# Three raw weight buffers instead of four, and three for the high parts instead of two, in a two-layer encoder step

## Chip, cores and metric

The kernel runs on one core of one Trainium2 chip. The metric is the device time of one execution in microseconds (us). Before the change it is 2569.72 us in the median of 3 runs (2569.0 to 2570.57).

## The reference, cut to what matters

One inference step of two encoder layers over 256 new frames of one stream and 32 frames of another that has 512 cached frames; D_MODEL is 2048. All arithmetic is in float32:

```
h = rms_norm(x, attn_norm[i])
y, state = mixer_i(h, ...)          # h @ w_in, attention of two kinds, concat @ w_out
x = x + y
x = x + square(relu(rms_norm(x, mlp_norm[i]) @ w_up[i])) @ w_down[i]
```

Layer 0's mixer holds a sparse attention with top-k selection (A) and a forgetting attention (B), layer 1's a stick-breaking attention (C) and a chunk-band attention (D). The outputs are x of both groups and the new keys, values and gates. Nearly all matmul work is the product of the 288 columns of x (or of the hidden units) with 188 full groups of weights and one narrow one.

## The kernel before, in words

**Work and tiles.** Activations stand transposed, 128 features on the partitions and T = 288 frames along the row. The weights of both layers are one stream `w` in memory, in the order of use: NG = 189 groups of 256 output features, each of CH = 4 chunks. A chunk is 128 partitions x 1024 floats (512 KB): CK = 4 tiles of the contraction times GF = 2 tiles of outputs of 128 x 128. That makes 756 chunks.

**Three products for one.** Each float32 chunk is split in two parts. ScalarE copies it from `raw` to `w_high` in the shorter format fp32r (the high part, `high`, L815 to L820). VectorE subtracts: `w_low` = `raw` - `w_high` (the low part, `low`, L1176 to L1181). TensorE adds three products into PSUM, high x high (L396, in the output projection L355), high x low (L397, L356) and low x high (L398, L357): 24 matmuls for a chunk. The narrow group `G_SMALL` (80 outputs, chunks 32 to 35) has one output tile, so 12.

**Buffers and gates.** `raw` has four places, chunk c in place c % 4; `w_high` and `w_low` have two each, c % 2. SyncE fills `raw` (L312 to L327): the first four chunks at once, with three x tiles between them on its queue, then in a loop over the groups, each refill waiting until the low part of chunk c-4 is there (L325, `low_ready` >= c-3). ScalarE's `high` waits for its raw chunk (`landed`) and for TensorE's release of chunk c-2 (`chunk_used` >= c-1, L819). VectorE's `low` waits for the high part (L1177) and for the same release (L1179). TensorE waits for the low part (L347, L383) and counts `chunk_used` up at a chunk's last matmul.

**Order around it.** Every engine's program is written out by hand, one after the other; only SyncE loops. In the groups of the projections and the MLP, ScalarE's `body` (L849) does the high parts of chunks 2 and 3 of a group and of 0 and 1 of the next, then the squares or gains of that group; VectorE's `before` (L1183) does low parts 2, 3 and the next 0, waits for the group's last matmul, evacuates PSUM (L1202, L1239 and L1241, L1246 and L1249, L1265), then does the next 1. Beside the B and D input projections and the first half of each output projection the attention is computed in windows, one chunk of weights and one slice of attention work each (`chunks_beside` L863, `phase_beside` L1309 and L436, `out_beside` L1341): ScalarE first does older exponentials of the window (L942, L943, L946, L1066), then the high part of the chunk two ahead, then the window's other work (norms L901 and L904, relu L1005, softplus L1053 to L1057, copies L956, L971). VectorE first normalizes (L1416 to L1422, L1615, L1618), evacuates if a group ends (L1326, L1338), then does the low part of the chunk two ahead, then scores and selections (L1383, L1396 to L1406, L1453 to L1479, L1589, L1599 to L1606, L1430). POOL adds masks (L1756) and issues its own loads of cached keys and values of 1 MB each (L1713 to L1717).

Of the kernel before, what the change touches and what calls it, by code (L numbers as in the profile page):

```python
# [7 lines left out]
ALU = mybir.AluOpType  # L8
ACT = mybir.ActivationFunctionType
AX = mybir.AxisListType  # L10
F32 = mybir.dt.float32
F32R = mybir.dt.float32r


P = 128
# [23 lines left out]
CH = KT // CK  # L39
CW = CK * GF * P  # L40
QUARTERS = 4
IN_A, SMALL_G, IN_B, OUT_G, QG = 8, 1, 12, 8, 16
G_INA = 0
G_SMALL = G_INA + IN_A
# [2 lines left out]
G_MLP0 = G_OUT0 + OUT_G  # L47
G_INC = G_MLP0 + QUARTERS * QG
G_IND = G_INC + IN_B
G_OUT1 = G_IND + IN_B  # L50
G_MLP1 = G_OUT1 + OUT_G
NG = G_MLP1 + QUARTERS * QG

# [83 lines left out]
def build(nc, ins, outs):  # L137
    with ExitStack() as ctx:
        def sb(name, shape, dt=F32):
            return ctx.enter_context(nc.sbuf_tensor(name, shape, dt))  # L140
# [3 lines left out]
        def sem(name):  # L144
            if name not in sems:
                sems[name] = ctx.enter_context(nc.semaphore(name))
            return sems[name]


        raw = sb("raw", [P, CH, CW])  # L150
        w_high = sb("w_high", [P, 2, CW], F32R)
        w_low = sb("w_low", [P, 2, CW], F32R)

        resid = sb("resid", [P, KT, T])
# [102 lines left out]
        for ph in PH:  # L257
            n = PH[ph]["nkv"]
            m = 2 if ph == "A" else 4
            at, k_at, v_at = {"A": (1280, 2048, 3072), "B": (4096, 1280, 7168), "C": (1280, 4352, 6400),  # L260
                              "D": (4096, 1280, 7168)}[ph]
# [25 lines left out]
        block = ctx.enter_context(nc.Block())  # L287


        landed = [sem(f"raw_landed{i}") for i in range(CH)]  # L290
        x_landed = [sem(f"x_landed{i}") for i in range(CH)]

        START_ORDER = ((1, 2, 6), (2, 6, 8), (3, 8, 8))
# [1 line left out]
        high_ready, low_ready, chunk_used = sem("high_ready"), sem("low_ready"), sem("chunk_used")  # L295
# [16 lines left out]
        @block.sync  # L312
        def _(sp):
            w = ins["w"]
            sp.dma_start(raw[:, 0, 0:CW // 2], w[0, :, 0:CW // 2]).then_inc(sem("raw_half"), 16)
            sp.dma_start(raw[:, 0, CW // 2:CW], w[0, :, CW // 2:CW]).then_inc(landed[0], 16)
            for kk in range(1, CH):

                sp.dma_start(raw[:, kk, :], w[kk, :, :]).then_inc(landed[kk], 16)
                sp.dma_start(resid[:, CK * kk:CK * kk + CK, :], ins["x"][:, CK * kk:CK * kk + CK, :])\  # L320
                  .then_inc(x_landed[kk], 16)
            with sp.Fori(1, NG) as n:
                for kk in range(CH):

                    sp.wait_ge(low_ready, n * CH + (kk - 3))  # L325
                    sp.dma_start(raw[:, kk, :], w[bass.ds(n * CH + kk, 1), :, :].rearrange("a p c -> p (a c)"))\
                      .then_inc(landed[kk], 16)  # L327


        @block.tensor  # L330
        def _(pe):
# [3 lines left out]
            def HID(k):  # L335
                return hid(True, k)[:, 0, :], hid(False, k)[:, 0, :]

            def out_pair(base, lead, half, j, before, window=None):

                e = base + lead + OUT_G * half + j  # L340
                pe.wait_ge(evacuated, e - 1)
                for i in range(HALF_CH):
                    c = base * CH + (OUT_G * half + j) * HALF_CH + i
                    if j == 0:

                        pe.wait_ge(hid_low_ready, before - 1 + i)
                    pe.wait_ge(low_ready, c + 1)  # L347
                    for k2 in range(CK):
                        k = 8 * half + CK * i + k2
                        high, low = HID(k)  # L350
                        for f in range(GF):
                            at = (k2 * GF + f) * P
                            out = ps[:, 2 * (e % 2) + f, 0:T]
                            wh = w_high[:, c % 2, at:at + P]
                            pe.matmul(out, wh, high, start=k % 8 == 0, stop=False)  # L355
                            pe.matmul(out, wh, low, start=False, stop=False)  # L356
                            last = pe.matmul(out, w_low[:, c % 2, at:at + P], high, start=False, stop=k % 8 == 7)  # L357
                    last.then_inc(chunk_used, 1)
                    if window is not None:
                        window(HALF_CH * j + i)  # L360
# [8 lines left out]
            def group(n, odd, moving, tiles=GF, rows=P, ready=None, apart=False, lead=0, window=None):  # L369

                if not isinstance(n, int) or n >= 2:
                    pe.wait_ge(evacuated, n - 1 + lead)
                for kk in range(CH):
                    halved = n == G_INA and kk == 0
                    if halved:
                        pe.wait_ge(x_low_ready, 1)
                        pe.wait_ge(sem("half_low"), 1)
                    else:  # L380
                        if ready is not None:
                            pe.wait_ge(ready[0], ready[1] + ready[2](kk))
                        pe.wait_ge(low_ready, n * CH + kk + 1)  # L383
                    for k2 in range(CK):
                        if halved and k2 == CK // 2:
                            pe.wait_ge(x_low_ready, 2)
                            pe.wait_ge(low_ready, 1)
                        k = kk * CK + k2
                        high, low = moving(k)
                        for f in range(tiles):  # L390
                            at = (k2 * GF + f) * P
                            out = ps[0:rows, 2 * odd + f, 0:T]
                            wh = w_high[:, kk % 2, at:at + rows]
                            end = k == KT - 1
                            out_low = ps[0:rows, 4 + 2 * odd + f, 0:T] if apart else out
                            pe.matmul(out, wh, high, start=k == 0, stop=end and apart)  # L396
                            pe.matmul(out_low, wh, low, start=k == 0 and apart, stop=False)  # L397
                            last = pe.matmul(out_low, w_low[:, kk % 2, at:at + rows], high,  # L398
                                             start=False, stop=end)
                    last.then_inc(chunk_used, 1)  # L400
                    if window is not None:
                        window(kk)
# [40 lines left out]
            def mlp(base, name, lead, i_norm):  # L443
                def quarter(q, first=False):
                    for j in range(8):
                        if first and j == 0:
                            group(base, base % 2, X, lead=lead, ready=x_tiles(i_norm), window=sum_after(i_norm, 1))
                        else:
                            group(base + q * QG + j, (base + j) % 2, X, lead=lead)
                    for j in range(8):  # L450

                        ready = (hid_low_ready, hid_at[name] + q * 8, lambda kk: 2 * (kk + 1)) if j == 0 else None
                        group(base + q * QG + 8 + j, (base + j) % 2, HID, ready=ready, lead=lead)
                quarter(0, first=True)
                for q in range(1, QUARTERS):
                    quarter(q)
# [351 lines left out]
        def _(act):  # L808
# [4 lines left out]
            nc.scalar.preload_act_table_set("natural_log_exp_and_others")  # L813

            def high(n, kk):  # L815
                act.wait_ge(landed[kk], (n + 1) * 16)
                if not isinstance(n, int) or n * CH + kk >= 2:

                    act.wait_ge(chunk_used, n * CH + (kk - 1))  # L819
                act.copy(w_high[:, kk % 2, :], raw[:, kk, :]).then_inc(high_ready, 1)  # L820

            def square_high(j, at):
                act.wait_ge(squared, at + 1)
# [34 lines left out]
            def plain(base, count, i_norm):  # L858
                body(base, i_norm=i_norm)
                for i in range(1, count):  # L860
                    body(base + i)
# [290 lines left out]
            mlp_quarter(G_MLP0, E_OUT0, 0, 0, i_norm=1)  # L1152
            for q in range(1, QUARTERS - 1):
                mlp_quarter(G_MLP0, E_OUT0, 0, q)
            mlp_quarter(G_MLP0, E_OUT0, 0, QUARTERS - 1, gain=2)
            plain(G_INC, IN_B, 2)
# [3 lines left out]
            mlp_quarter(G_MLP1, E_OUT1, 1, 0, i_norm=3)  # L1160
            for q in range(1, QUARTERS - 1):
                mlp_quarter(G_MLP1, E_OUT1, 1, q)
# [4 lines left out]
        def _(dve):  # L1167
# [6 lines left out]
                dve.wait_ge(sem("dve_chain"), chain[0])  # L1174

            def low(n, kk):  # L1176
                dve.wait_ge(high_ready, n * CH + kk + 1)  # L1177
                if not isinstance(n, int) or n * CH + kk >= 2:
                    dve.wait_ge(chunk_used, n * CH + (kk - 1))  # L1179
                dve.tensor_tensor(w_low[:, kk % 2, :], raw[:, kk, :], w_high[:, kk % 2, :].bitcast(F32), ALU.subtract)\  # L1180
                   .then_inc(low_ready, 1)  # L1181

            def before(n, last=False, i_norm=None):  # L1183
# [814 lines left out]
```

## Time and profile before

| What | us |
|---|---|
| median of 3 runs | 2569.72 |
| the profiled execution | 2569.38 |
| its span, first to last instruction | 2567.6 |
| TensorE busy (matmuls) | 2537.4 |
| VectorE busy | 1391.8 |
| ScalarE busy | 1008.7 |
| POOL busy | 63.0 |
| mean granted TensorE clock | 0.997 of full |
| HBM traffic | 170 GB/s over the span |

Busy time of TensorE is the union of records that overlap: the matmuls are pipelined. An engine's idle time before a group of instructions is put down to the event that came last. A row of the timeline has the start, the duration, the engine, the line, the operation, what it writes and reads with its shapes, and in brackets the idle time before it with what ended it. Times in a row are us from the start of the span, means of one instruction ns.

### The profile page before, as it was taken

Reading aid. Unit: us, or ns where it says so; the run is one execution under the profiler, and the core shown is the slowest. Engines: PE = TensorE matmul, PEld = TensorE weight load, DVE = VectorE, ACT = ScalarE, POOL = GpSimd, SP = SyncE. Lnnn points to the kernel's source line nnn. Section 1 sums busy time; section 2 is a strip of 40 time slices with the busy share of each in tenths; the row PEclk is TensorE's granted clock in tenths of the full one; section 3 lists DMA queues with packets and bytes.
Section 4 is the critical chain, followed back from the end, with each engine's and each line's share of the span. In section 5 each row is a group of like instructions: output and inputs, shape, how many; then the busy total and the mean of one; then the engine's idle time right before and its main releaser. Section 6 shows DMA issues by size and latency. Waiting matters only on the chain.

```text
span 2567.6 us, 47008 instructions
## 1 busy us (share of the span) xinstructions
PE 2537.4 (99%) x19265; PEld 2500.0 (97%) x19265; DVE 1391.8 (54%) x1648; ACT 1008.7 (39%) x1277; POOL 63.0 (2%) x105
## 2 busy tenths in 40 slices
PE   8999999999999999999999999999999999999998
PEld 8989999999999999999999998999999999999998
DVE  5577766654554454455544554666545544544543
ACT  5343544433333333334433444444333333333332
POOL 0002020000000000000000000000000000000000
PEclk9999999999999999999999999999999999999999
DMA  6445555444444444444444545544444544444453
GB/s 219 168 154 177 187 191 213 164 165 164 165 168 169 165 165 165 169 168 164 165 164 166 184 151 206 202 173 164 165 166 166 169 165 164 166 169 167 165 178 130
DMA packets 118994, 439.29 MB, mean 171 GB/s; under 512 B 14450, under 2 KB 14844, under 8 KB 116500
## 3 DMA queue, kind: packets, MB, share of 16 engines
q1 hardware_dynamic: 109440, 398.18, 45.0%
q0 software_dynamic: 6352, 31.26, 3.4%
q10 hardware_dynamic: 3012, 7.05, 0.8%
q8 instruction: 152, 2.49, 0.4%
q14 instruction: 38, 0.31, 0.0%
HBM read 426.17 MB, written 10.19 MB: 170 GB/s over the span
## 4 chain that ended last, share of the span: by engine, by line
PE 95%; DVE 2%; issue 1%; ACT 1%; DMA 1%; POOL 0%; SPq 0%; ACTq 0%; DVEq 0%; POOLq 0%
PE ps L396 28%; PE ps L398 28%; PE ps L397 28%; PE ps L355 2%; PE ps L357 2%; PE ps L356 2%; DVE w_low L1180 1%; PE ps L573 1%; ACT w_high L820 1%; DMA resid<-in_x 1%; PE ps L525 0%; PE ps L574 0%; PE ps L588 0%; PE ps L628 0%; PE ps L471 0%
## 5 line engine op out<-in xcount | busy, mean ns | idle before, releaser
L1180 DVE TENSOR_TENSOR w_low<-raw,w_high 128x1024 fp32r<-128x1024 f32 x755 | 924.4, 1224 | 946.2 <-ACT w_high L820 944.0
L820 ACT CAST w_high<-raw 128x1024 fp32r<-128x1024 f32 x755 | 791.9, 1049 | 1394.0 <-PE ps L398 1313.9
L396 PE MATMUL ps<-x_parts,w_high 128*128 128x288 f32 x3472 | 1036.8, 299 | 12.8 <-DVE w_low L1180 8.6
L397 PE MATMUL ps<-x_parts,w_high 128*128 128x288 f32 x3472 | 1022.7, 295 | 0.0
L398 PE MATMUL ps<-x_parts,w_low 128*128 128x288 f32 x3472 | 1021.3, 294 | 0.0
L396 PEld LDWEIGHTS ps<-x_parts,w_high 128*128 128x128 f32 x3472 | 651.4, 188 | 21.3 <-issue 10.4
L397 PEld LDWEIGHTS ps<-x_parts,w_high 128*128 128x128 f32 x3472 | 656.7, 189 | 2.1 <-issue 1.9
L398 PEld LDWEIGHTS ps<-x_parts,w_low 128*128 128x128 f32 x3472 | 655.8, 189 | 0.0
L396 PE MATMUL ps<-hid_parts_a,w_high 128*128 128x288 f32 x1024 | 302.3, 295 | 0.0
L397 PE MATMUL ps<-hid_low_b,w_high 128*128 128x288 f32 x1024 | 302.3, 295 | 0.0
L398 PE MATMUL ps<-hid_high_b,w_low 128*128 128x288 f32 x1024 | 302.3, 295 | 0.0
L396 PE MATMUL ps<-hid_high_b,w_high 128*128 128x288 f32 x1024 | 301.3, 294 | 0.0
L397 PE MATMUL ps<-hid_parts_a,w_high 128*128 128x288 f32 x1024 | 301.1, 294 | 0.0
L398 PE MATMUL ps<-hid_parts_a,w_low 128*128 128x288 f32 x1024 | 300.7, 294 | 0.0
L397 PEld LDWEIGHTS ps<-hid_parts_a,w_high 128*128 128x128 f32 x1024 | 193.5, 189 | 0.0
L398 PEld LDWEIGHTS ps<-hid_parts_a,w_low 128*128 128x128 f32 x1024 | 193.3, 189 | 0.0
L397 PEld LDWEIGHTS ps<-hid_low_b,w_high 128*128 128x128 f32 x1024 | 192.4, 188 | 0.0
L398 PEld LDWEIGHTS ps<-hid_high_b,w_low 128*128 128x128 f32 x1024 | 192.3, 188 | 0.0
L396 PEld LDWEIGHTS ps<-hid_high_b,w_high 128*128 128x128 f32 x1024 | 192.1, 188 | 0.0
L396 PEld LDWEIGHTS ps<-hid_parts_a,w_high 128*128 128x128 f32 x1024 | 191.9, 187 | 0.0
L355 PE MATMUL ps<-hid_parts_a,w_high 128*128 128x288 f32 x256 | 78.2, 305 | 0.0
L1265 DVE TENSOR_TENSOR resid<-resid,ps 128x576 f32<-128x576 f32 x64 | 48.3, 754 | 55.1 <-PE ps L398 55.1
(342 smaller groups left out, 1724.9 us busy)
## 6 DMA issues: line engine op xcount, KB each, us to landing
raw<-in_w SPq DMA_DIRECT2D x755, 512.0 KB, 3.3
tmp<-norm_rows ACTq DMA_DIRECT2D x6, 576.0 KB, 4.2
proj<-norm_rows ACTq DMA_DIRECT2D x4, 576.0 KB, 4.7
out_y<-resid POOLq DMA_DIRECT2D x8, 288.0 KB, 2.5
scr<-in_k_past_B POOLq DMA_DIRECT2D x2, 1024.0 KB, 5.5
scr<-in_v_past_B POOLq DMA_DIRECT2D x2, 1024.0 KB, 7.9
scr<-in_k_past_C POOLq DMA_DIRECT2D x2, 1024.0 KB, 7.2
scr<-in_v_past_C POOLq DMA_DIRECT2D x2, 1024.0 KB, 7.7
```

The source lines that it names most:

```text
L355: pe.matmul(out, wh, high, start=k % 8 == 0, stop=False)
L356: pe.matmul(out, wh, low, start=False, stop=False)
L357: last = pe.matmul(out, w_low[:, c % 2, at:at + P], high, start=False, stop=k % 8 == 7)
L396: pe.matmul(out, wh, high, start=k == 0, stop=end and apart)
L397: pe.matmul(out_low, wh, low, start=k == 0 and apart, stop=False)
L398: last = pe.matmul(out_low, w_low[:, kk % 2, at:at + rows], high, start=False, stop=end)
L573: pe.matmul(ps[:, 7, 0:TP], v[:, 0, :], w[:, 0:TP], start=True, stop=False)
L820: act.copy(w_high[:, kk % 2, :], raw[:, kk, :]).then_inc(high_ready, 1)
L1180: dve.tensor_tensor(w_low[:, kk % 2, :], raw[:, kk, :], w_high[:, kk % 2, :].bitcast(F32), ALU.subtract)\
L1265: dve.tensor_tensor(r, r, ps[:, 2 * odd:2 * odd + 2, 0:T], ALU.add).then_inc(evacuated, 1)
```

## The change

`raw` gets three places and `w_high` three, both indexed by c % 3 (`HB = 3`); `w_low` keeps two. Chunk counts are no longer taken by group, since 3 does not divide 4: SyncE loops over 252 triples of chunks, `high` and `low` compute the chunk number c = 4n + kk. The refill of a raw place waits for the low part of chunk c-3. The high part of chunk c waits for the release of chunk c-3, the low part as before for that of chunk c-2. Raw and high together take as much memory as before.

```diff
+HB = 3
-        raw = sb("raw", [P, CH, CW])
-        w_high = sb("w_high", [P, 2, CW], F32R)
+        raw = sb("raw", [P, HB, CW])
+        w_high = sb("w_high", [P, HB, CW], F32R)
         w_low = sb("w_low", [P, 2, CW], F32R)
...
-        landed = [sem(f"raw_landed{i}") for i in range(CH)]
+        landed = [sem(f"raw_landed{i}") for i in range(HB)]
...
             for kk in range(1, CH):
-                sp.dma_start(raw[:, kk, :], w[kk, :, :]).then_inc(landed[kk], 16)
+                if kk < HB:
+                    sp.dma_start(raw[:, kk, :], w[kk, :, :]).then_inc(landed[kk], 16)
                 sp.dma_start(resid[:, CK * kk:CK * kk + CK, :], ins["x"][:, CK * kk:CK * kk + CK, :])\
                   .then_inc(x_landed[kk], 16)
-            with sp.Fori(1, NG) as n:
-                for kk in range(CH):
-                    sp.wait_ge(low_ready, n * CH + (kk - 3))
-                    sp.dma_start(raw[:, kk, :], w[bass.ds(n * CH + kk, 1), :, :].rearrange("a p c -> p (a c)"))\
-                      .then_inc(landed[kk], 16)
+            with sp.Fori(1, NG * CH // HB) as n:
+                for b in range(HB):
+                    sp.wait_ge(low_ready, n * HB + (b - 2))
+                    sp.dma_start(raw[:, b, :], w[bass.ds(n * HB + b, 1), :, :].rearrange("a p c -> p (a c)"))\
+                      .then_inc(landed[b], 16)
...
-                            wh = w_high[:, c % 2, at:at + P]
+                            wh = w_high[:, c % HB, at:at + P]
...
-                            wh = w_high[:, kk % 2, at:at + rows]
+                            wh = w_high[:, (n * CH + kk) % HB, at:at + rows]
...
             def high(n, kk):
-                act.wait_ge(landed[kk], (n + 1) * 16)
-                if not isinstance(n, int) or n * CH + kk >= 2:
-                    act.wait_ge(chunk_used, n * CH + (kk - 1))
-                act.copy(w_high[:, kk % 2, :], raw[:, kk, :]).then_inc(high_ready, 1)
+                c = n * CH + kk
+                act.wait_ge(landed[c % HB], (c // HB + 1) * 16)
+                if c >= HB:
+                    act.wait_ge(chunk_used, c - HB + 1)
+                act.copy(w_high[:, c % HB, :], raw[:, c % HB, :]).then_inc(high_ready, 1)
...
             def low(n, kk):
-                dve.wait_ge(high_ready, n * CH + kk + 1)
-                if not isinstance(n, int) or n * CH + kk >= 2:
-                    dve.wait_ge(chunk_used, n * CH + (kk - 1))
-                dve.tensor_tensor(w_low[:, kk % 2, :], raw[:, kk, :], w_high[:, kk % 2, :].bitcast(F32), ALU.subtract)\
+                c = n * CH + kk
+                dve.wait_ge(high_ready, c + 1)
+                if c >= 2:
+                    dve.wait_ge(chunk_used, c - 1)
+                dve.tensor_tensor(w_low[:, c % 2, :], raw[:, c % HB, :], w_high[:, c % HB, :].bitcast(F32), ALU.subtract)\
                    .then_inc(low_ready, 1)
```

## Rows read from the trace of the kernel before

**Rows 1.** The page: the span, then busy time of each engine

```profile
span 2567.6 us, 47008 instructions
...
PE 2537.4 (99%) x19265; PEld 2500.0 (97%) x19265; DVE 1391.8 (54%) x1648; ACT 1008.7 (39%) x1277; POOL 63.0 (2%) x105
```

**Rows 2.** Costliest groups: count | busy us, mean ns | idle us before, releaser

```profile
L1180 DVE TENSOR_TENSOR w_low<-raw,w_high 128x1024 fp32r<-128x1024 f32 x755 | 924.4, 1224 | 946.2 <-ACT w_high L820 944.0
L820 ACT CAST w_high<-raw 128x1024 fp32r<-128x1024 f32 x755 | 791.9, 1049 | 1394.0 <-PE ps L398 1313.9
...
L398 PE MATMUL ps<-hid_parts_a,w_low 128*128 128x288 f32 x1024 | 300.7, 294 | 0.0
```

**Rows 3.** Timeline of ScalarE in a quiet stretch of the first MLP

```profile
1000.96 1.05 ACT L820 CAST w_high<-raw 128x1024 fp32r<-128x1024 f32 x1 [2.13 <-PE ps L398]
1004.15 1.05 ACT L820 CAST w_high<-raw 128x1024 fp32r<-128x1024 f32 x1 [2.13 <-PE ps L398]
```

**Rows 4.** Waits of TensorE, whole span: us in total, times, longest

```profile
PE ps L396 <- DVE w_low L1180: 8.6, 7, 3.1
...
PE ps L573 <- DVE hid_low_b L1430: 3.8, 2, 2.2
...
PE ps L556 <- DVE tmp L1422: 1.0, 1, 1.0
PE ps L573 <- DVE acc L1615: 0.3, 1, 0.3
```

**Rows 5.** The chain that ended last, at the start: start, duration, what

```profile
3.13 13.37 DMA resid<-in_x
```

**Rows 6.** Timeline of TensorE and VectorE around the narrow group, 119 to 132 us

```profile
120.92 1.23 DVE L1180 TENSOR_TENSOR w_low<-raw,w_high 128x1024 fp32r<-128x1024 f32 x1 [2.00 <-ACT w_high L820]
122.07 0.75 DVE L1239 TENSOR_TENSOR tmp<-ps,tmp 128x576 f32<-128x576 f32 x1
122.21 0.36 PE L396 MATMUL ps<-x_parts,w_high 128*80 128x288 f32 x1 [0.93 <-DVE w_low L1180]
124.80 0.36 PE L396 MATMUL ps<-x_parts,w_high 128*80 128x288 f32 x1 [0.77 <-DVE w_low L1180]
129.15 0.37 PE L396 MATMUL ps<-x_parts,w_high 128*128 128x288 f32 x1 [0.87 <-DVE w_low L1180]
131.13 0.46 DVE L1241 TENSOR_TENSOR proj<-tmp,rinv 80x288 f32<-80x288 f32 x1
```

**Rows 7.** Timeline of VectorE at 158 us and of TensorE at 189 us

```profile
158.50 1.00 DVE L1479 SCALAR_TENSOR_TENSOR scr<-scr,iwbf 128x256 f32<-128x256 f32 x2 [1.39 <-ACT scr L1005]
...
189.03 0.40 PE L396 MATMUL ps<-x_parts,w_high 128*128 128x288 f32 x1 [0.44 <-DVE w_low L1180]
```

**Rows 8.** Timeline of VectorE, low parts before the stalls at 318 and 358 us

```profile
315.50 1.23 DVE L1180 TENSOR_TENSOR w_low<-raw,w_high 128x1024 fp32r<-128x1024 f32 x1 [0.38 <-ACT w_high L820]
...
342.32 1.23 DVE L1180 TENSOR_TENSOR w_low<-raw,w_high 128x1024 fp32r<-128x1024 f32 x1 [0.38 <-ACT w_high L820]
```

**Rows 9.** Timeline of VectorE, low parts before the stalls at 1522 and 1642 us

```profile
1520.10 1.23 DVE L1180 TENSOR_TENSOR w_low<-raw,w_high 128x1024 fp32r<-128x1024 f32 x1 [2.23 <-ACT w_high L820]
...
1625.84 1.23 DVE L1180 TENSOR_TENSOR w_low<-raw,w_high 128x1024 fp32r<-128x1024 f32 x1 [0.38 <-ACT w_high L820]
...
1630.53 1.23 DVE L1180 TENSOR_TENSOR w_low<-raw,w_high 128x1024 fp32r<-128x1024 f32 x1 [0.54 <-ACT w_high L820]
```

**Rows 10.** Timeline of ScalarE and TensorE around the stall at 1559 us

```profile
1557.57 0.66 ACT L1066 ACTIVATE scr<-scr 128x544 f32<-128x544 f32 x1 [3.71 <-DVE scr L1606]
...
1560.56 0.37 PE L396 MATMUL ps<-x_parts,w_high 128*128 128x288 f32 x1 [1.29 <-DVE w_low L1180]
```

**Rows 11.** Raw refills: issue to landing of L326, then DMA issues from 414 us

```profile
DMA to landing us min/median/max: 3.0/3.3/12.3
...
raw<-in_w SPq DMA_DIRECT2D x1, 512.0 KB, 9.6
```

**Rows 12.** Busy time of each engine, granted clock and DMA, 196 to 199.4 us

```profile
196.00:199.40 3.40, 3.40 (x19) 2.19 (x17) 0.25 (x1) 0.00 (x0) 2.20 (x4) 0.50 0.77 273
```

## Prediction

> **What bounds the kernel now.** I read the page first. TensorE is busy for 99% of a span of 2567.6 us [rows 1], and that span is what the time is made of: the profiled execution took 2569.38 us, 1.8 us more than its span, and lies 0.34 us under the median of 2569.72. The costliest groups come next: 755 conversions on ScalarE (the high part, 1.05 us each) and 755 on VectorE (the low part, 1.22 us) feed TensorE [rows 2]. VectorE stands idle before its conversion for 946 us, nearly all of it for ScalarE, and ScalarE stands idle for 1394 us, nearly all for TensorE's release of a buffer. That looks like a big reserve; it is not, because both idle in the shadow of TensorE. The timeline of a quiet stretch shows it: two high conversions start 3.19 us apart, one per chunk of 24 matmuls, so 0.133 us per matmul [rows 3]. One chunk after TensorE's release needs 1.05 + 1.22 us and about 0.1 of hand-over, 2.4 of the 3.19 us. So the third view, who waited for whom on TensorE, decides: it waits 8.6 us in 7 places for the low part, and 3.8 us, 1.0 us and 0.3 us for attention tiles that stand behind conversions on VectorE [rows 4]. A matmul's record is 0.294 us long and the next starts after 0.133 [rows 2, 3], so a real stall is the shown idle time plus 0.16. Of the 8.6, 3.1 us lie in the start-up, where the chain runs through the landing of an x tile [rows 5] and not through a release. What the change can reach is therefore single microseconds in 2569.7.
>
> **Part 1: the third high buffer.** Chunk c's high part now waits for the release of chunk c-3 instead of c-2. Where ScalarE has nothing older to wait for, it converts one chunk period earlier, and the low part starts at its own gate (still two buffers, chunk c-2 released) instead of 1.1 us later (1.05 plus hand-over). In the quiet stretches this 1.1 us is hidden under matmuls and costs or brings nothing; were that cover gone (chunks under 2.4 us) it would be worth up to 1.1 us a chunk. The places where it shows, one by one:
>
> (a) The narrow group, four chunks of 12 matmuls, 1.6 us each, shorter than the 2.4 us of conversions. Its stalls are 0.93, 0.77 and 0.87 us idle [rows 6], each plus 0.16: 3.05 us. After the change: the first low part starts at 119.8 instead of 120.92 and ends at 121.0, when TensorE would start anyway: no stall. Behind it on VectorE stand two evacuations, L1239 of 0.75 us [rows 6] and L1241, which I take as long; then the next low part runs 122.5 to 123.7, and the chunk that waits for it starts at 123.75 instead of 124.80. From there a low part of 1.22 us fits into a chunk of 1.6 us, and the third stall goes. The next full chunk starts at 126.9 instead of 129.15: 2.2 us. What is late next: the gate values that TensorE transposes right after that chunk stand behind one more low part and two evacuations of 0.45 us (the last at 131.13 [rows 6]); they come at about 130.4, and TensorE would be there at 130.1. I take back 0.3 us and book 1.9. Bounds: 0.9 if the raw chunks land a microsecond late here, since releases now follow each other in 1.2 to 2.6 us, and 2.2.
>
> (b) At 188 us the stall (0.44 us idle, 0.6 in all [rows 7]) is the end of a run in which VectorE never rests from 158.50 on; it was started by a wait for ScalarE's L1005 [rows 7], which stood behind a high part and a norm. Without that high part the norm still waits for TensorE's sums, so I give 0.35 of the 0.6 us. Bounds 0 and 0.6.
>
> (c) At 318 us: the low part at 315.50 waited 0.38 us for its high part, because an evacuation of 0.76 us had already covered the rest [rows 8]. What follows to TensorE's wait for L1422 is a chain without rest, so 0.37 us come back. (d) The same before the 358 us stall: the low part at 342.32 waited 0.38 us [rows 8]; the later high parts of this chain stand behind the exponentials of the head, in the order of the code, and gain nothing. 0.37 us of 2.4. Bounds for each 0 and 1.05, the length of one high part.
>
> (e) At 1522 us nothing else covers the wait: 2.23 us idle before the low part at 1520.10 [rows 9]. It starts 1.1 us earlier and the stall of 0.45 us goes whole. (f) Before 1642 us two waits of 0.38 and 0.54 us [rows 9]; the first moves the exponentials forward too, and 0.66 us of 1.8 come back (0.38 at the first; at the second VectorE is then free at 1629.6, the high part, which no longer waits for TensorE, is ready at 1629.87, and the low part starts there instead of at 1630.53). Bounds 0.4 and 1.05.
>
> (g) At 1559 us TensorE waits idle for 1.29 us (and at 1544 for about as long), but here the high part at 1558 stands behind an exponential that waits 3.71 us for VectorE's own work [rows 10]. No buffer shortens that: 0.
>
> Sum: 1.9 + 0.35 + 0.37 + 0.37 + 0.45 + 0.66 = 4.1 us.
>
> A rule to weigh here: in the rows TensorE has gaps that follow each other only in the narrow group (three in 7 us [rows 6]); the rest are single ones. The Trainium skill, "Perfetto Trace Analysis", section Optimization Strategy, takes the same gap repeating on the engine that should be saturated as a sign of too few buffers. By that sign alone the sum would be 1.9 us and not 4.1.
>
> **Part 2: three raw buffers instead of four.** The refill of a raw buffer waits for low part c-3 instead of c-4. Low part c-3 is itself 1.1 us earlier, so in a quiet stretch a refill is issued 2.1 us later against TensorE. How long may it take? Counted from the moment at which the engines see the release for chunk k: before, the low part ends after 2.4 us and the refill is issued at 2.5; TensorE wants chunk k+4 five periods after it went on itself, 0.16 earlier, at 15.8, less 2.4 for the conversions: 10.9 us. After: issued at 1.4, chunk k+3 wanted at 12.6, less 2.4: 8.8 us. The transfers take 3.3 us in the median and 12.3 at most [rows 11], and those over 10 are start-up transfers that queue behind each other. After the start the longest I find is 9.6 us, at 414.7 us, beside POOL's loads of a megabyte each [rows 11]. There the new allowance is passed by 0.8 us if the transfer is just as long; but it is issued later, when more of the other load is through, so I take 0. Bounds 0 and 1.0. At the start the fourth chunk is no longer issued at once but after the first low part, at 8.5 us, in the place where the fifth was; the x tile behind it lands sooner by a chunk, but TensorE waits there for the x tile before it: 0. SyncE runs 251 rounds of three instead of 188 of four; it only waits. The memory is the same in total, no instruction of the four computing engines is added or removed, and the matmuls' addresses only rotate over three places.
>
> **Part 3: the clock.** From 196.0 to 199.4 us the granted clock is 0.50 (1.2 of 2.4 GHz), behind a stretch of very small matmuls [rows 12]. Its price is half of 3.4 us, 1.7 us. The small matmuls stay, so I take it as unchanged; it may fall away or hit a second stretch, which gives 1.7 us to either side for the range.
>
> **Forecast:** 2569.72 - 4.1 = 2565.6 us, by the median; the profiled execution would go to 2565.3.
>
> **Rivals.** More comes back (2563.8): the chains (c), (d), (f) return a whole high part of 1.05 us instead of 0.37, 0.37 and 0.66, 1.8 us more. For it: they are chains without rest, in which any earlier start travels. Against it: VectorE's evacuations already covered part of those waits. Only the narrow group (2567.8): in the attention windows VectorE's order of work, not the high part, sets the end. For it: in most windows VectorE goes from op to op. Against it: the idle times in [rows 8, 9] name ScalarE's high part. No gain (2569.7), the change not doing what it says: ScalarE meets its older waits first and is never early. Against it: its idle time before high parts ends with TensorE's release, not with its own work [rows 2]. Slower (2575): raw chunks arrive late. At the four places where POOL loads megabytes (about 206, 411, 1430 and 1608 us) transfers would have to take about 11 us, 2.3 over the allowance of 8.8, and this mechanism decides from 8.8 us on; four times 2.3 eats the 4.1 and 5.1 more. Against it: the longest seen is 9.6. The Trainium skill, "DMA: Bandwidth & Descriptors", section Issuing engines are not separate DMA queues, speaks for it: transfers issued from different engines run on the same DMA engines and interleave. By that rule, the row of 9.6 us beside POOL's load agrees.
>
> **How the numbers follow.** Forecast 0.55, more 0.2, only the narrow group 0.15, no gain 0.04, slower 0.06. The range runs from 2562.6 (the rival with more and part of the clock's 1.7) to 2568.6 (the narrow group alone, with its lower bound of 0.9 or a late transfer); no gain, slower and the far tail of more are left out. A measurement of this kernel can tell about 0.2%, 5.1 us, from no change: faster means under 2564.6. That holds for the rival with more and some 0.07 of the forecast: 0.27. Slower 0.06, the rest 0.67.
>
> **What would show it.** Right: TensorE's waits for the low part drop from 8.6 us to 6 or 7 with one left in the narrow group; VectorE's idle time for ScalarE falls by hundreds of us in quiet stretches, and moves to TensorE's release; the 1544 and 1559 us stalls stand. Wrong: TensorE or ScalarE waiting for raw transfers anywhere after the start, the narrow group's three stalls still there, or the 2.4 and 1.8 us stalls gone whole.

## The result and the profile after

| | before | after |
|---|---|---|
| median of 8 runs each, us | 2569.34 (2567.4 to 2570.8) | 2561.32 (2559.55 to 2562.91) |
| profiled execution, us | 2569.38 | 2559.89 |
| its span, us, and mean granted clock | 2567.6, 0.997 | 2558.1, 0.998 |

The ratio is 0.9967, with an interval of 0.9958 to 0.9976. The change brings 8.0 us by the medians where 4.1 were forecast, and the time lies 1.3 us under the low end of the range. It is faster by more than 0.2%.

The page of the changed kernel, its span, its busy times and the two groups of conversions:

```profile
span 2558.1 us, 47073 instructions
...
PE 2533.8 (99%) x19265; PEld 2499.8 (98%) x19265; DVE 1375.5 (54%) x1648; ACT 1000.4 (39%) x1277; POOL 62.4 (2%) x105
...
L1184 DVE TENSOR_TENSOR w_low<-raw,w_high 128x1024 fp32r<-128x1024 f32 x755 | 922.7, 1222 | 756.1 <-PE ps L400 726.5
L823 ACT CAST w_high<-raw 128x1024 fp32r<-128x1024 f32 x755 | 792.7, 1051 | 962.9 <-PE ps L400 866.6
```

The counts are those of [rows 1, 2], and the busy times of the two groups are theirs within 2 us. What moved is the idle time. VectorE now waits for TensorE's release before its low part (726.5 us) and hardly for ScalarE (944.0 us before, [rows 2]): the high part is ready first. ScalarE's own idle time there fell from 1394 to 963 us. Nearly all of this stays in TensorE's shadow.

The waits of TensorE in the changed kernel (us in total, times, longest):

```profile
PE ps L398 <- DVE w_low L1184: 5.1, 5, 1.6
PE ps L398 <- DVE x_parts L1286: 3.9, 2, 2.8
PE ps L575 <- DVE hid_low_b L1434: 2.4, 2, 1.6
...
PE ps L558 <- DVE tmp L1426: 0.5, 1, 0.5
```

Against [rows 4] the first fell from 8.6 us in 7 places to 5.1 in 5, the third from 3.8 to 2.4, and the last from 1.0 to 0.5. Summed over all rows of the view this is 5.8 us less. And two waits of the changed kernel, for raw chunks and for high parts:

```profile
ACT w_high L823 <- DMA raw<-in_w: 79.3, 30, 5.8
...
DVE w_low L1184 <- ACT w_high L823: 10.9, 23, 2.8
```

The first row is new at this line: ScalarE waits for transfers 30 times.

**Where the time came from.** Both kernels issue the same 19265 matmuls and small TensorE operations in the same order, so each start can be laid beside its partner. The last one starts at 2556.8 us before and at 2547.3 after. What a stretch takes above the pace of its matmuls, from the start-to-start times of all of them, in us:

| stretch | before | after | difference |
|---|---|---|---|
| start-up, to about 30 us | | | -0.5 |
| narrow group, 119 to 132 us | 2.44 | 0.45 | -2.0 |
| windows of block A, to about 330 us | 4.09 | 2.21 | -1.9 |
| windows of block B (358 us) | 2.06 | 1.49 | -0.6 |
| windows of block C, 1425 to 1560 us | 5.03 | 2.70 | -2.3 |
| 1560 to 1612 us | 0.35 | 0.69 | +0.3 |
| windows of block D (1642 us) | 2.03 | 1.24 | -0.8 |
| half clock at 196 us | 1.67 | 0 | -1.7 |

The rows but the first and the last sum to -7.2 us (unrounded): that is the change at work. The half-clock stretch of [rows 12] is not in the profile taken after (the same stretch has a granted clock of 1.00), but the stretch is not the change's doing for good: among the runs of the changed kernel those with a mean clock of 0.998 or 0.999 took 2559.55 to 2560.7 us, those with 0.996 or 0.997 took 2561.9 to 2562.9. Nor is the start-up shown to be its doing: experiments 8 and 9, which start as the changed kernel does, stand 0.2 us behind and 0.9 us ahead of the kernel before at 30 us.

**The narrow group.** The timeline of the changed kernel, VectorE and the one stall of TensorE that is left:

```profile
119.22 1.23 DVE L1184 TENSOR_TENSOR w_low<-raw,w_high 128x1024 fp32r<-128x1024 f32 x1 [1.98 <-PE ps L400]
...
120.36 0.75 DVE L1243 TENSOR_TENSOR tmp<-ps,tmp 128x576 f32<-128x576 f32 x1
...
121.15 0.76 DVE L1245 TENSOR_TENSOR proj<-tmp,rinv 128x576 f32<-128x576 f32 x1
...
121.82 2.35 DVE L1184 TENSOR_TENSOR w_low<-raw,w_high 128x1024 fp32r<-128x1024 f32 x2
...
123.10 0.36 PE L398 MATMUL ps<-x_parts,w_high 128*80 128x288 f32 x1 [0.78 <-DVE w_low L1184]
```

The first low part starts on TensorE's release, ends at 120.45, and the chunk that needs it starts at 120.50 without a wait. Two evacuations stand behind it, then the next low part, which ends at 123.0: one stall of 0.78 us idle where there were three of 0.93, 0.77 and 0.87 [rows 6]. That is the course that step (a) had written down. After 132 us the gate values cost 0.2 us in small gaps without a row, where (a) had taken back 0.3.

**The gain that no wait shows.** One head window of block C, before the change, the last matmul of a chunk and the two products behind it, with what VectorE does ahead of them:

```profile
1459.83 1.23 DVE L1180 TENSOR_TENSOR w_low<-raw,w_high 128x1024 fp32r<-128x1024 f32 x1 [0.38 <-ACT w_high L820]
...
1462.11 0.56 DVE L1615 SCALAR_TENSOR_TENSOR scr<-scr 128x384 f32<-128x384 f32 x1 [0.59 <-ACT scr L1066]
...
1462.45 0.29 PE L398 MATMUL ps<-x_parts,w_low 128*128 128x288 f32 x1
...
1462.72 0.70 PE L573 MATMUL ps<-scr 128*128 128x256 f32 x2
...
1463.26 0.38 PE L574 MATMUL ps<-scr 128*128 128x128 f32 x2
```

and the same window after:

```profile
1452.38 1.21 DVE L1184 TENSOR_TENSOR w_low<-raw,w_high 128x1024 fp32r<-128x1024 f32 x1
...
1454.65 0.56 DVE L1619 SCALAR_TENSOR_TENSOR scr<-scr 128x384 f32<-128x384 f32 x1 [0.59 <-ACT scr L1069]
...
1455.45 0.29 PE L400 MATMUL ps<-x_parts,w_low 128*128 128x288 f32 x1
...
1455.59 0.60 PE L575 MATMUL ps<-scr 128*128 128x256 f32 x2
...
1456.02 0.38 PE L576 MATMUL ps<-scr 128*128 128x128 f32 x2
```

The low part no longer waits 0.38 us for its high part, and all that VectorE does behind it comes sooner. There is no bracket on TensorE in either window. But before, the start-to-start times are 0.27 and 0.54 us, after 0.14 and 0.43: 0.24 us gone in this window. VectorE's L1615 ended at 1462.67, and L573 started 0.05 us behind it: TensorE waited. The wait can't be seen as idle time, since the record of the matmul ahead of it is 0.29 us long and covers a gap of 0.27. After, the same operation ends at 1455.21, 0.38 us before TensorE needs it. Eight windows have it: seven lose 0.24 to 0.28 us, and that at 1522 us, the only one with a row in [rows 4], 0.56.

**The late transfer.** At 1609 us TensorE loses 0.3 us. Two transfers are late there. ScalarE waits for a raw chunk that was issued at 1598.7 us and took 8.0 us. VectorE waits for the tile `proj`, which ScalarE's queue had issued at 1597.2 and which took 9.3 us, and the low part stands behind the two operations on it.

```profile
1606.70 2.08 ACT L823 CAST w_high<-raw 128x1024 fp32r<-128x1024 f32 x2 [5.80 <-DMA raw<-in_w]
...
1606.56 1.55 DVE L1370 SCALAR_TENSOR_TENSOR proj<-proj,qk_gain 128x576 f32<-128x576 f32 x2 [2.30 <-DMA proj<-norm_rows]
1608.02 1.22 DVE L1184 TENSOR_TENSOR w_low<-raw,w_high 128x1024 fp32r<-128x1024 f32 x1
```

The high part is done at 1607.76, and VectorE comes free only at 1608.02. So what the low part waits for last is `proj` and not the raw chunk. Experiment 11 settles it: with four raw buffers the high part is done at 1604.58, and TensorE loses the same 0.3 us.

```profile
1603.52 1.06 ACT L823 CAST w_high<-raw 128x1024 fp32r<-128x1024 f32 x1 [2.11 <-PE ps L400]
...
1607.09 1.55 DVE L1386 SCALAR_TENSOR_TENSOR proj<-proj,qk_gain 128x576 f32<-128x576 f32 x2 [2.32 <-DMA proj<-norm_rows]
1608.55 1.22 DVE L1187 TENSOR_TENSOR w_low<-raw,w_high 128x1024 fp32r<-128x1024 f32 x1
```

In the kernel before this load took 7.2 us and VectorE did not wait for it. Why it takes longer in the changed kernel is not shown.

### The profile page after: what moved, and what is told of

Its sections match the earlier page's. It is cut to its first block, busy times and chain, and to the rows that moved or that the text cites. A ratio compares the mean times of both kernels' runs of the same rounds, so it can differ in the third digit from the quotient of the medians.

```text
span 2558.1 us, 47073 instructions
## 1 busy us (share of the span) xinstructions
PE 2533.8 (99%) x19265; PEld 2499.8 (98%) x19265; DVE 1375.5 (54%) x1648; ACT 1000.4 (39%) x1277; POOL 62.4 (2%) x105
## 4 chain that ended last, share of the span: by engine, by line
PE 94%; DVE 3%; issue 1%; ACT 1%; DMA 1%; POOL 0%; ACTq 0%; SPq 0%; DVEq 0%; POOLq 0%
PE ps L398 28%; PE ps L400 28%; PE ps L399 28%; PE ps L357 2%; PE ps L359 2%; PE ps L358 2%; DVE w_low L1184 1%; PE ps L575 1%; DMA resid<-in_x 1%; PE ps L527 0%; ACT w_high L823 0%; PE ps L576 0%; DVE scr L1483 0%; PE ps L590 0%; DVE proj L1370 0%
## 5 line engine op out<-in xcount | busy, mean ns | idle before, releaser
L1184 DVE TENSOR_TENSOR w_low<-raw,w_high 128x1024 fp32r<-128x1024 f32 x755 | 922.7, 1222 | 756.1 <-PE ps L400 726.5
L398 PE MATMUL ps<-hid_parts_a,w_high 128*128 128x288 f32 x1024 | 302.4, 295 | 0.0
L399 PE MATMUL ps<-hid_parts_a,w_high 128*128 128x288 f32 x1024 | 301.1, 294 | 0.0
L1250 DVE SCALAR_TENSOR_TENSOR tmp<-ps,rinv 128x576 f32<-128x576 f32 x64 | 48.5, 757 | 120.2 <-PE ps L400 120.2
```

The lines of the kernel that those rows point to most:

```text
L1184: dve.tensor_tensor(w_low[:, c % 2, :], raw[:, c % HB, :], w_high[:, c % HB, :].bitcast(F32), ALU.subtract)\
L1250: dve.scalar_tensor_tensor(tmp2, ps[:, 2 * odd:2 * odd + 2, 0:T], 0.0, rb, ALU.max, ALU.mult)\
```

## The experiments

Edits are shown against the changed kernel; where I give "excess" it is the sum of the table above. The ratios are to the kernel before, timed beside each; its median was 2569.15 to 2570.41 us in these rounds.

**1. The gate alone.** Buffers as in the changed kernel, but the high part waits for chunk c-2 again.

```
-                if c >= HB:
-                    act.wait_ge(chunk_used, c - HB + 1)
+                if c >= 2:
+                    act.wait_ge(chunk_used, c - 1)
```

> Kernel after with one thing put back: the high part of chunk c waits for the release of chunk c-2 again, though three high buffers and three raw buffers stay. Theory (the earlier start of the high part is all of the 8.0 us): 2569 us as before, ratio 0.999 to 1.001, the three stalls of the narrow group back (3.05 us), VectorE's idle time ended by ScalarE back above 900 us. Rival (the layout, the refill order or the clock gave part of it): 2563 to 2566 us.

Measured: 2572.31 us (2567.91 to 2573.91, 11 runs), ratio 1.0005 (0.9996 to 1.0014). The whole gain of the changed kernel hangs on this one wait. Excess in the narrow group 2.46, in A 4.13, in C 5.02, in D 2.08 us: all back at the values of before. Block B has 4.18, against 2.06 before and 1.49 after, and this is new. The trace of this kernel, the idle time of VectorE before its low parts (costliest groups):

```profile
L1184 DVE TENSOR_TENSOR w_low<-raw,w_high 128x1024 fp32r<-128x1024 f32 x755 | 924.8, 1225 | 946.8 <-ACT w_high L823 944.6 <-DVE scr L1459 1.4
```

its timeline at 424 us:

```profile
423.82 1.05 ACT L823 CAST w_high<-raw 128x1024 fp32r<-128x1024 f32 x1 [4.67 <-DMA raw<-in_w]
...
426.18 0.40 PE L357 MATMUL ps<-hid_high_b,w_high 128*128 128x288 f32 x1 [1.79 <-DVE w_low L1184]
```

its DMA issues from 412 to 415 us, and the windows view behind the stall (us, busy time of PE, PEld, DVE, ACT and POOL, then granted clock, DMA share, GB/s):

```profile
raw<-in_w SPq DMA_DIRECT2D x1, 512.0 KB, 9.6
```

```profile
427.10:430.50 3.40, 3.40 (x16) 3.40 (x16) 1.68 (x2) 0.14 (x1) 0.00 (x0) 0.50 0.63 188
```

With the late gate and three raw buffers the allowance of the prediction's part 2 is 12.6 - 2.4 - 2.5 = 7.7 us. The transfer beside POOL's loads took 9.6, so 1.9 us of stall are due; 1.79 + 0.16 = 1.95 came. The same sum holds at this place in experiments 3, 6 and 7, with transfers of 10.0, 8.8 and 9.1 us: 2.3, 1.1 and 1.4 us are due, and 2.4, 1.2 and 1.5 came. Behind the stall of this kernel the clock went to 0.50 (1.2 GHz) for 3.4 us, which cost another 1.6.

**2. and 3. The other two corners.** The number of raw, high and low buffers becomes three constants; 4 raw with 3 high, and 3 raw with 2 high. For the ninth buffer of the first, one small table (neg_cum) moves into a part of k_bd that is not yet in use, with a wait for B_rows ahead of the rows that overwrite it, and `scr` is made a little shorter.

```
-HB = 3
+RB, HB, LB = 4, 3, 2
...
-        raw = sb("raw", [P, HB, CW])
+        raw = sb("raw", [P, RB, CW])
```

> Third high buffer alone: four raw buffers as before, three high buffers with the gate c-3 as after (room made by letting the negated gate sums share the place of a key tile not yet written, and by a slightly shorter scratch). Theory (depth of raw costs next to nothing): 2561 us like after, at most 0.4 us less, because the one stall of 0.35 us behind a late refill at 1609 us goes; ScalarE's 79 us of waits for raw transfers go to under 10. Rival (the fourth raw buffer is worth something): 2558 or less.

> Three raw buffers alone, two high buffers as before. Theory: same as before, 2569 us, ratio 0.999 to 1.001. Refills are issued a chunk later but land before the high part could start anyway. Rival (fewer raw buffers shorten or lengthen something by themselves): over 2 us away from 2569.

Measured: 4 raw, 3 high 2561.27 us (2559.95 to 2562.26, 5 runs), ratio 0.9964 (0.9951 to 0.9978). 3 raw, 2 high 2571.58 us (2570.4 to 2573.57, 11 runs), ratio 1.0006 (0.9997 to 1.0015). So the third high buffer brings the gain with either number of raw buffers. The fourth raw buffer is worth nothing beside three high ones: ScalarE's waits for raw chunks fall from 79.3 to 2.3 us, and the excess is the same in every stretch within 0.1 us but 1560 to 1612 us (0.33 against 0.69), where `proj` took 8.3 us instead of 9.3 and the 0.3 us are not lost. Experiment 11 loses them with four raw buffers too, so the late refill, which I had named as their cause, is not it. The fourth raw buffer is worth something beside two high ones: with three the stall at 427 us stands, and I had expected none there. The timeline of 3 raw, 2 high:

```profile
424.99 1.04 ACT L823 CAST w_high<-raw 128x1024 fp32r<-128x1024 f32 x1 [5.11 <-DMA raw<-in_w]
...
427.35 0.55 PE L357 MATMUL ps<-hid_high_b,w_high 128*128 128x288 f32 x1 [2.24 <-DVE w_low L1184]
```

**4. and 5. More and fewer.** 2 raw with 3 high, and 3 raw with 4 high, by the same constants.

> Two raw buffers, three high buffers with the gate c-3. By the working of the allowance (refill issued 1.4 us after a release, chunk wanted three periods of 3.19 us later less 2.4 us of conversions: 5.6 us against a median transfer of 3.3) the quiet stretches still hide the transfers, and stalls appear only where POOL's loads stretch a transfer to 6 to 9.6 us, some 5 to 15 us in all: 2566 to 2576. Rival (depth of raw matters in every chunk): ScalarE's part starts 1.5 us late each time and TensorE waits in most chunks, over 2700 us.

> Kernel after with four high buffers and the gate c-4. Theory: one chunk of lead is enough, 2561 us as after. With three raw buffers the high part then waits for its raw chunk in most chunks (issued 1.4 us, landed 4.7 us after a release), hundreds of us of ScalarE's idle time, which cost nothing. Rival: more lead gives back still more, 2559 or less.

Measured: 2 raw, 3 high 2598.68 us (2597.4 to 2603.43, 4 runs), ratio 1.0115 (1.0100 to 1.0131). The waits of ScalarE and TensorE there:

```profile
ACT w_high L823 <- DMA raw<-in_w: 1232.3, 601, 7.5
...
PE ps L398 <- DVE w_low L1184: 18.6, 25, 3.1
```

ScalarE waits for 601 of 755 raw chunks, and 37 us more than in the changed kernel reach the end. That is above my range and far below the rival in which every chunk is late. I had expected the quiet stretches to hide the transfers, and they do not quite: 12 of the 37 us come from 480 to 1425 us and after 1650 us, in stalls such as this one:

```profile
1121.48 0.40 PE L398 MATMUL ps<-x_parts,w_high 128*128 128x288 f32 x1 [1.02 <-DVE w_low L1184]
```

Some 3 us more are two stretches of 3.4 us at a granted clock of 0.50, beside two stalls of 3.8 us (that end at 364.7 and 430.8 us). 3 raw, 4 high: 2561.68 us (2560.49 to 2564.24, 7 runs), ratio 0.9971 (0.9960 to 0.9982), with 855.4 us of ScalarE's waits for raw chunks in 441 places:

```profile
ACT w_high L823 <- DMA raw<-in_w: 855.4, 441, 6.9
```

A fourth high buffer brings nothing: the high part then waits for its data instead of its buffer, and both were hidden already.

**6. and 7. The early gate in one place.** As experiment 1, but the gate is early for the chunks of the narrow group alone, or for those of block C's windows alone.

```
+                    act.wait_ge(chunk_used, c - 2 if 33 <= c <= 37 else c - 1)
...
+                    act.wait_ge(chunk_used, c - 2 if 4 * G_IND + 2 <= c <= 4 * G_IND + 49 else c - 1)
```

> Kernel after with the early gate (release of chunk c-3) for chunks 33 to 37 alone, the late gate elsewhere. Prediction's term (a): 1.9 us come back at the narrow group and nowhere else; its stalls go from three to one; against late_gate 2 us less, about 2569 us.

> The early gate for the chunks of the attention windows C alone. Theory (small stalls hidden under the matmul records): in each of the eight head windows TensorE's gap ahead of the value matmuls L575 goes from about 0.30 us start to start to 0.13 and the next from 0.32 to 0.22, 0.27 us a window and 0.56 in the window at 1522 us, 2.4 us in all against late_gate. Rival (the prediction's term (e) alone): 0.45 us.

Measured: narrow 2568.43 us (2567.23 to 2571.28, 10 runs), ratio 0.9999 (0.9990 to 1.0009); block C 2569.80 us (2566.14 to 2571.40, 10 runs), ratio 1.0002 (0.9992 to 1.0011). Neither time alone is told apart from experiment 1, whose interval overlaps both; the traces are. Narrow: excess there 0.25 instead of 2.46 us, A, C and D within 0.2 us of experiment 1. Block C: 2.68 instead of 5.02, the narrow group at 2.45, and 0.73 instead of 0.35 from 1560 to 1612 us, so the 0.3 us lost there are a price of the early gate. The gain is local to where the gate is early and the places add. Block B has 3.4 and 3.7 us in these two: the stall beside POOL's loads again, 1.2 and 1.5 us long.

**8. and 9. The stalls that stand.** The high part is issued ahead of the exponentials of its window, in block C's later heads, or in the windows of B and D.

```
+                    c = base * CH + w + 2
+                    first = w < count and (base in (G_OUT0, G_OUT1))
+                    if first:
+                        high(c // CH, c % CH)
                     before(w)
-                    if w < count:
-                        c = base * CH + w + 2
+                    if w < count and not first:
                         high(c // CH, c % CH)
```

For block C the condition is `base == G_IND and any(n >= H for n in jobs_at("C", w, 3, 1))`.

> Kernel after, and in the two windows of C that hold the exponentials of the sample jobs the high part goes ahead of the exponential on ScalarE. Theory (term (g) of the prediction: there the order of the code sets the end, and no buffer): the stalls of 1.35 and 1.44 us before the weights at 1535 and 1550 us shrink to 0.4 or less, 2 to 2.7 us less than after, about 2559. Rival (VectorE's own chain sets the end there): no change at these two places.

> Kernel after, and in all windows of B and D the high part goes ahead of the window's exponentials. Theory: with the third buffer it fits into ScalarE's wait for VectorE's maxima (2.6 us idle), VectorE's waits of 0.2 to 0.4 us for the high part go, and the stalls of 1.7 and 1.0 us at 352 and 1633 us shrink by 0.5 to 1 each: 1 to 2 us less than after. Rival: the high part delays the exponentials by up to 1.05 us a window and the stalls grow: 1 to 4 us more.

Measured: C 2559.63 us (2558.48 to 2561.81, 5 runs), ratio 0.9965 (0.9952 to 0.9979); B and D 2560.01 us (2558.80 to 2560.83, 6 runs), ratio 0.9965 (0.9953 to 0.9977). The excess falls by 1.0 us in C, half of what I expected, and by 0.8 us in B and D, where I expected 1 to 2. The timeline of the kernel with C's high parts first:

```profile
1530.84 1.03 ACT L823 CAST w_high<-raw 128x1024 fp32r<-128x1024 f32 x1
...
1537.38 0.40 PE L398 MATMUL ps<-x_parts,w_high 128*128 128x288 f32 x1 [1.03 <-DVE w_low L1187]
...
1551.35 0.37 PE L398 MATMUL ps<-x_parts,w_high 128*128 128x288 f32 x1 [0.46 <-DVE w_low L1187]
```

The second stall gives 0.83 of its 1.29 us, the first only 0.17 of its 1.20: its high part is done at 1531.87, and the low part starts only at 1536.11, since VectorE's own chain of scans and an evacuation stand ahead of it. Once the high part is early, VectorE's order of work is what stands.

**10. All of it together**, with one low part of the narrow group ahead of its evacuations, and with the low part ahead in the one window of C where VectorE is late:

```
+                    ahead = prev == "C" and w == START["C"][H] + 1
+                    g, c = w // CH, base * CH + w + 2
+                    if ahead:
+                        low(c // CH, c % CH)
                     first(w)
```

> Kernel after with four changes of order: high part ahead of the exponentials in B and D and in the two sample windows of C, the low part ahead of VectorE's clearing and evacuation in the first of these, and in the narrow group the third low part ahead of the evacuation. By the stalls left: 0.8 us (B, D), 1.0 (C) and about 0.6 more for the low part, 0.9 (narrow): 3.3 us less than after, 2558 us, ratio 0.9950 to 0.9960. Rival (each order moves the wait to the next instruction): 2560 to 2561.

Measured: 2557.85 us (2556.77 to 2560.00, 5 runs), ratio 0.9961 (0.9947 to 0.9974). The last matmul starts at 2544.2 us, 3.1 sooner than in the changed kernel. By the ratios' intervals the two are not told apart; against experiment 12, timed beside it, its median is 3.1 us lower. In the trace 2.0 us of this come in C, of which the early low part brings 1.0, and 0.9 in B and D. The new order in the narrow group brings nothing, where I had expected 0.9: its stall has moved by one chunk, from 123.10 to 124.66 us.

```profile
124.66 0.36 PE L398 MATMUL ps<-x_parts,w_high 128*80 128x288 f32 x1 [0.76 <-DVE w_low L1187]
```

**11. and 12. Is a buffer still missing?** The same with 4 raw buffers; and the changed kernel with 3 low buffers.

> The kernel best with four raw buffers (room made as in r4h3). Theory: 0.35 us less than best, the stall behind a late refill at 1609 us; 2558 us. Rival (with the orders tightened the refills of three buffers come late): over 1 us less than best.

> Kernel after with three low buffers too (gate of the low part also c-3). Theory: the order on VectorE and not its buffer sets what is left, so 2560.5 to 2561.5 us as after. Rival (the low buffer is the next bound): 1 to 4 us less, with the stalls at 122 and 312 us gone.

Measured: 2557.73 us (2557.12 to 2560.18, 5 runs), ratio 0.9957 (0.9943 to 0.9970), and 2560.97 us (2559.18 to 2562.94, 6 runs), ratio 0.9970 (0.9958 to 0.9981). By their times neither adds anything: as experiment 10, and as the changed kernel. In the trace with three low buffers the narrow group keeps its one stall (0.75 us idle, at 123.61), and only the 0.3 us at 1609 us are not lost.

## Why the prediction missed

**The mechanism was right.** The gain is the high part's gate and nothing else (experiment 1), it comes in the places that the third high buffer reaches, and the raw buffer costs next to nothing beside three high ones (experiment 2).

**The step that failed is the sum of part 1**, which took TensorE's stalls from the view of waits alone, with the sentence that a real stall is the shown idle time plus 0.16 us. For a shown stall this holds. But a short stall has no row. The first 0.16 us of it lie under the record ahead, and a short rest of idle time is not listed either. Here a matmul of the kernel before starts 0.38 us behind the last, 0.25 too late, and has no bracket:

```profile
226.50 0.29 PE L398 MATMUL ps<-x_parts,w_low 128*128 128x288 f32 x1
226.88 0.40 PE L396 MATMUL ps<-x_parts,w_high 128*128 128x288 f32 x1
```

There are many: the eight windows of C gave 2.3 us, 1.9 more than the 0.45 booked for (e), and three gaps from 220 to 231 us gave 0.9. These 2.8 us are in no term.

**Terms that were too small.** (c) came to 0.47 instead of 0.37, (d) to 0.64 instead of 0.37, (f) to 0.79 instead of 0.66: 0.5 us together. With the 2.8 and less the 0.3 lost at 1609 us, 4.1 becomes 7.1, against 7.2 in the traces. The other 0.8 of the 8.0 lie within what start-up (0.5 here) and clock (1.7) change from run to run, and no run splits them further.

**Terms that were right.** (a) 2.0 us against 1.9, with the same stall left and for the reason given. (b) 0.32 against 0.35. (g) the stalls of about 1.2 and 1.3 us stand, for the order of the code; experiment 8 shows that their high part's place is worth 1.0 us of them.

**Part 2.** The bounds of 0 to 1.0 held: no loss in the changed kernel is shown to come from a raw chunk. Its longest raw transfer after the start took 8.8 us (issued at 1425.4), just the allowance, and TensorE lost nothing there. Where the allowance is passed, in experiments 1, 3, 6 and 7, the stall is what it says within 0.1 us. What I did not do was to work it out for two high buffers, where it is 7.7 us; so for 3 raw, 2 high I expected nothing and met the stall. The sign named as wrong, ScalarE waiting for raw chunks after the start, came true 30 times with 79 us in all, and no loss on TensorE follows from it: an engine off the path may wait. By the Trainium skill, "DMA: Bandwidth & Descriptors", section Issuing engines are not separate DMA queues, transfers issued from SyncE and from POOL share the DMA engines; the 9.6 us beside POOL's loads, against 3.3 in the median, agree, and in experiment 1 they reach TensorE.

**The rule on gaps.** The narrow group's repeating stalls gave 2.0 us and the rest of the kernel 5.2. The Trainium skill, "Perfetto Trace Analysis", section Optimization Strategy, reads repeating gaps on the engine to be saturated as a possible sign of too few buffers. By that rule, the windows of block C agree, as they repeat too, once the starts are compared; the estimate of 1.9 us that I made from it had counted shown gaps only.

**Part 3 and the rivals.** The clock's 1.7 us had the right size. "More comes back" was the nearest rival (2563.8), but for the wrong chains: (c), (d) and (f) didn't return a whole high part each. The slower rival would have needed transfers of 11 us.

## What to carry to other kernels

When an engine is busy for 99%, look for its stalls in the start-to-start times of its instructions and not in its idle time: a pipelined record can cover a wait, and many small ones can be worth as much as the few that have a row. A buffer's worth lies in who may start earlier because of it, so give the spare memory to the stage whose release is waited for, and check the other stage's allowance (periods until the data is wanted, less the work after landing) against the longest transfer seen, for every pairing of buffer counts. Sums over an engine in the shadow, 79 or 855 us of waits, say nothing about the time.

## What the hardware showed unexpectedly

- A wait on TensorE costs more than its gap: in the traces the instruction behind the one that waited starts 0.20 to 0.24 us after it instead of 0.13 (0.32 instead of 0.21 for 256 columns), up to 0.1 us more.
- The stall of 1.95 us at 426 us in experiment 1, and of 2.4 us at 427 in experiment 3, was followed by a stretch at a granted clock of 0.50 (1.2 GHz). The stalls of 1.2 and 1.5 us at that place in experiments 6 and 7 were not, nor was the one of 2.4 us at 358 us in the kernel before. In experiment 4 each of the two stalls of 3.8 us had one, behind it or from its last 0.5 us on. The stretch at about 196 us comes and goes between executions. Each stretch of 3.4 us costs 1.6 or 1.7 us, as much as many a stall here.
- A raw chunk was 8.0 us in flight and ScalarE waited 5.8 us for it, and the 0.3 us that TensorE lost there belong to another transfer, of 9.3 us from ScalarE's own queue, that VectorE waited for.
